# Expert tiles spread over all slots, down weights cast on the way in, and own tiles normalised first

**Trace summary.** One profiled execution on the slowest core, in us unless ns is written; L12 is line 12 of the kernel. 1 busy time (PEld: TensorE's weight loads), 2 busy tenths in 40 slices (PEclk: granted clock), 3 DMA queues, 4 the chain that ended last, 5 costly groups with the idle time before them and its releaser, 6 DMA issues.

```text
span 2476.4 us, 38732 instructions; the slowest of 8 cores (2445.3 to 2476.4 us)
## 1 busy us (share of the span) xinstructions
PE 1923.5 (78%) x11674; PEld 1011.4 (41%) x11833; DVE 1161.1 (47%) x1564; ACT 703.3 (28%) x1131; POOL 390.0 (16%) x603
## 2 busy tenths in 40 slices
PE   2689999768999789999887999177998999993000
PEld 2356464333444356474333445143444444441000
DVE  4554446443335453635652336733333333443565
ACT  5443233003325442322202224221222222221111
POOL 3100000011101100000011101022332333331111
PEclk9999978889999799986998999599999999997555
DMA  8499958999946699946999967368887788404998
GB/s 219 127 115 116 114 79 111 121 124 149 139 79 225 223 112 111 120 76 104 121 123 135 120 90 263 153 225 294 286 299 260 262 300 309 166 2 136 324 326 307
DMA packets 89941, 431.29 MB, mean 174 GB/s; under 512 B 19337, under 2 KB 23689, under 8 KB 68624
## 3 DMA queue, kind: packets, MB, share of 16 engines
q0 software_dynamic: 48848, 186.81, 49.2%
q1 hardware_dynamic: 40896, 241.99, 29.3%
HBM read 692.81 MB, written 192.41 MB: 357 GB/s over the span
## 4 chain that ended last, share of the span: by engine, by line
PE 65%; DMA 20%; DVE 6%; issue 5%; ACT 2%; SPq 1%; POOL 1%; DVEq 0%; ACTq 0%; POOLq 0%
PE bank L169 47%; PE bank L160 18%; DMA arena<-z_rows 7%; DVE arena L169 6%; DMA arena<-w_conv_in 5%; DMA arena<-xn_rows,arena 4%; DMA arena<-x 2%; DMA arena<-w_gate 2%; ACT arena L169 2%; SPq L169 1%; DMA x_rows<-arena 1%; DVEq L151 0%; POOL arena L169 0%; POOL z_rows L160 0%; DMA z_rows<-arena 0%
## 5 line engine op out<-in xcount | busy, mean ns | idle before, releaser
L169 PE MATMUL bank<-arena 128*128 128x512 bf16 (+4 forms) x7034 | 1269.0, 340 | 156.6 <-DVE arena L169 51.6
L169 PEld LDWEIGHTS bank<-arena 128*128 128x128 bf16 (+1 forms) x7128 | 650.4, 109 | 764.1 <-issue 276.7
L169 DVE TENSOR_TENSOR arena<-arena,bank 128x512 f32<-128x512 f32 (+2 forms) x407 | 290.3, 717 | 702.8 <-PE bank L160 321.2
L160 PE MATMUL bank<-arena 128*128 x2216 | 535.2, 382 | 30.3 <-issue 21.1
L160 PEld LDWEIGHTS bank<-arena 128*128 128x128 bf16 x2280 | 216.2, 98 | 271.2 <-issue 78.1
L169 ACT COPY arena<-bank 128x512 f32<-128x512 f32 (+2 forms) x251 | 141.0, 562 | 479.4 <-PE bank L169 239.0
L169 PE MATMUL bank<-ident_bf,arena 128*128 128x128 bf16 x1780 | 158.1, 236 | 125.4 <-DVE arena L169 47.7
L169 ACT ACTIVATE arena<-arena 128x1024 bf16<-128x1024 f32 (+3 forms) x162 | 143.6, 905 | 354.4 <-DVE arena L169 302.1
L169 DVE TENSOR_TENSOR arena<-bank,arena 128x512 f32<-128x512 f32 x258 | 171.6, 685 | 95.8 <-PE bank L169 56.0
L169 POOL DMA_DIRECT2D w_bf<-w_experts x96 | 50.8, 529 | 1016.3 <-PE bank L169 999.5
L169 PEld LDWEIGHTS bank<-ident_bf,arena 128*128 128x128 bf16 x1780 | 131.6, 106 | 187.3 <-issue 139.3
(11 more groups left out here) (49 smaller groups left out, 667.0 us busy)
## 6 DMA issues: line engine op xcount, KB each, us to landing
arena<-w_bf SPq DMA_DIRECT2D x95, 3072.0 KB
w_bf<-w_experts POOLq DMA_DIRECT2D x96, 1024.0 KB, 20.6
arena<-x SPq DMA_DIRECT2D x80, 512.0 KB, 7.0
arena<-z_rows SPq DMA_DIRECT2D x32, 1024.0 KB, 20.6
x_rows<-arena SPq DMA_DIRECT2D x32, 512.0 KB, 5.3
arena<-x_rows SPq DMA_DIRECT2D x32, 512.0 KB, 17.6
out<-arena SPq DMA_DIRECT2D x32, 512.0 KB, 16.5
arena<-w_qkv POOLq DMA_DIRECT2D x18, 512.0 KB, 21.5
```

What stands on the lines that cost most here:

```text
L160: ins = getattr(e, name)(*a, **{x: (v.fn() if x in late else v) for x, v in k.items()})
L169: ins = getattr(e, name)(*a, **k)
```

**Starting point.**

| what | before |
|---|---|
| time, median of 3 runs (lowest, highest) | 2489.25 us (2472.0, 2674.57) |
| time of the profiled execution | 2477.92 us |
| its span (slowest core), spans of the 8 cores | 2476.4 us, 2445.3 to 2476.4 |
| granted clock of the cores | 0.886 to 0.893 |
| PE / DVE / ACT / POOL busy | 78% / 47% / 28% / 16% |
| chain of waits by engine: PE, DMA, DVE, issue | 65%, 20%, 6%, 5% |
| opening norms up to the barrier | 0 to 99 us |
| first unit, second unit (from the chain of waits) | to about 867 us, to about 1545 us |
| router | 1545 to 1616 us, PE busy 19.25 us, DVE busy 52.58 us |
| experts, 95 slots | 1616 to 2258 us |
| final sum and norm | 2258 to 2476 us, DMA share 0.94 |

**Task.**

```python
h = rmsnorm(x, norm_mix_g)
proj = h @ w_in                                   # 6656 columns
q, k, v, bg, cg, xin, gate_logits = jnp.split(proj, split_at, axis=-1)
y_a = dilated_attention_mixer(q, k, v) @ w_attn_out   # 3 groups of 4 heads, (window, dilation) (128,1) (512,4) (2048,16)
y_b = short_conv_mixer(bg, cg, xin, conv_w) @ w_conv_out
gates = jax.nn.sigmoid(gate_logits + b_gate).reshape(B, S, 2, D)
x = x + (gates[:, :, 0] * y_a + gates[:, :, 1] * y_b) @ w_out
h2 = rmsnorm(x, norm_ffn_g)
# hierarchical_moe: top-1 of 4 groups, then top-2 of its 8 experts, with gate weights
for e in range(32):
    hid = jax.nn.silu(t @ w1[e]) * (t @ w3[e])
    out = out + combine[:, e:e + 1] * (hid @ w2[e])   # two nonzero weights a token
x = x + out
return rmsnorm(x, norm_final_g)
```

**Patch.** Five things are done. (1) In the first unit the 16 own tiles and the two halo tiles beside them are normalised first, with the query projections of group 0 among them; the other 14 halo tiles are normalised between the K and V projections of group 0, the barrier is gone, and V waits only for the blocks of `hT` that it reads. (2) A norm is split into three steps (statistics, scaling, transpose) with other work between them, and in the interleaved norms the next load of x follows the scaling. (3) Only w1 and w3 are cast ahead (64 transfers in place of 96, none during the gates); w2 is loaded as f32 under the experts and cast by the transfer (`ring_cast`, on POOL's queue), one slot behind the load of w1 and w3. (4) The live slots are spread evenly over the 95: the n-th live tile goes to slot n * 95 / live, and the empty slots lie between. (5) Six buffers in place of four for gathered rows and for results, with gathers issued five slots ahead in place of three, and ring loads of w1 and w3 six in place of five.

```diff
-        def norm_fin(src_ap, src_bufs, gcol, dst_ap, dst_buf, xn_ap, xn_buf, si, pbank, on_dve=False):
+        def norm_scale(src_ap, src_bufs, xn_ap, xn_buf, si, on_dve=False):
             st = b_stat[si % 64]
             cc = stat_c[:, si % 64:si % 64 + 1]
             if on_dve:
@@ -327,21 +334,23 @@
             else:
                 S.op("act", lambda e: e.activation(out=xn_ap, in_=src_ap, func=AF.Identity, scale=cc),
                      reads=src_bufs + [st], writes=[xn_buf])
+
+        def norm_trans(gcol, dst_ap, dst_buf, xn_ap, xn_buf, pbank, gbuf):
             pt = bank_bf(pbank)
             S.op("pe", [lambda e, c=c: e.transpose(out=pt[:, c, :], in_=xn_ap[:, c * 128:(c + 1) * 128], identity=ident_bf[:, :])
                         for c in range(8)], reads=[xn_buf, b_ident], writes=[pb[pbank]])
             S.op("dve", lambda e: e.tensor_tensor(out=dst_ap, in0=pt[:, :, :], in1=gcol[:, :].unsqueeze(2).to_broadcast([128, 8, 128]), op=ALU.mult),
-                 reads=[pb[pbank], b_const], writes=[dst_buf])
+                 reads=[pb[pbank], gbuf], writes=[dst_buf])
...
-            if pc[0] >= 3 * NE:
+            if pc[0] >= 2 * NE:
                 return
             S._wait("pool", (S.esem["pe"], S.ecnt["pe"]))
-            while n > 0 and pc[0] < 3 * NE:
-                ex, j = divmod(pc[0], 3)
+            while n > 0 and pc[0] < 2 * NE:
+                ex, j = divmod(pc[0], 2)
                 pc[0] += 1
                 n -= 1
                 js = slice(j * 4096, (j + 1) * 4096)
...
+                if i < self.n:
+                    k, m = i % len(self.xts), i % len(self.xns)
+                    norm_scale(self.xts[k], [self.bxt[k]], self.xns[m], self.bxn[m], self.si0 + i, on_dve=self.dve_odd and i % 2 == 1)
+
+            def trans(self, i):
+                m = i % len(self.xns)
+                c = hcol(self.u, self.order[i] * 128)
+                norm_trans(g1col, hT[:, :, c:c + 128], b_hT[c // 512], self.xns[m], self.bxn[m], self.banks[i % len(self.banks)], b_g1)
...
             if u == 0:
-                p1 = P1(0, 0, NT_EXT, [view(128 * KB + i * 4 * KB, [128, D], F32) for i in range(NXS)], b_xt,
-                        [view(96 * KB + i * 2 * KB, [128, D], BF16) for i in range(4)], b_xn, view(104 * KB, [128, D], BF16), (0, 1, 2, 3), 0, True)
+                b_q = Buf("q")
+                own = list(range(8, 24)) + [7, 24]
+                halo = [t for i in range(7) for t in (6 - i, 25 + i)]
+                p1 = P1(0, own + halo, [view(128 * KB + i * 4 * KB, [128, D], F32) for i in range(NXS)], b_xt,
+                        [view(184 * KB + i * 2 * KB, [128, D], BF16) for i in range(4)], b_xn, view(192 * KB, [128, D], BF16), (0, 1, 2, 3), 0, True)
+                S.dma("sp", lambda e: e.dma_start(out=g1col[:, :], in_=g1_d[:, :]), writes=[b_g1], sembuf=b_g1)
                 for t in range(NXS - 1):
                     p1.dma(t)
+                S.op("dve", lambda e: e.memset(ones_sq[:, :], 1.0), writes=[b_rc2])
+                zero_q(b_q)
+                for t in range(3):
+                    p1.stat(t)
+                p1.scale(0)
+                for t in range(len(own)):
+                    p1.stat(t + 3)
+                    p1.scale(t + 1)
+                    p1.dma(t + NXS - 1)
+                    p1.trans(t)
+                    if t == 0:
+                        S._wait("pool", (S.esem["pe"], S.ecnt["pe"]))
+                        load_qkv(0)
                     if t == 3:
                         load_consts()
-                S.op("dve", lambda e: e.memset(ones_sq[:, :], 1.0), writes=[b_rc2])
-                b_q0 = Buf("q")
-                zero_q(b_q0)
-                for t in range(2):
-                    p1.stat(t)
-                for t in range(NT_EXT):
-                    p1.dma(t + NXS - 1)
-                    p1.stat(t + 2)
-                    p1.fin(t)
-                    if t == 8:
-                        S._wait("pool", (S.esem["pe"], S.ecnt["pe"]))
-                        load_qkv(0)
-                S.barrier()
+                    if t % 4 == 1 and t > 4:
+                        for c in range(2):
+                            q_block(b_wqkv, c, t // 4 - 1, 4 + (t // 4 * 2 + c) % 4)
+                p1.banks = (4, 5)
                 S.op("dve", [lambda e: e.tensor_copy(out=Lb[:, :], in_=rc[:, 0:128]), lambda e: e.tensor_copy(out=iob[:, :], in_=rc[:, 128:256])],
...
+            nh = [18]
+
+            def halo_tile(frac):
+                while u == 0 and nh[0] < NT_EXT and nh[0] - 18 < 14 * frac:
+                    i = nh[0]
+                    nh[0] += 1
+                    p1.stat(i + 3)
+                    p1.scale(i + 1)
+                    p1.dma(i + NXS - 1)
+                    p1.trans(i)
+                    if nh[0] == NT_EXT:
+                        inherit(b_acc_od, b_xt)
+                        inherit(b_wcv[0], b_xn + [b_sq])
+                        inherit(b_wcv[1], b_xn + [b_sq])
...
+                        if u > 0 or g > 0:
+                            q_block(bw, c, tb, pbi % 4)
+                            pbi += 1
...
+                    for ib, (e0, kn) in enumerate(kblocks):
+                        if g == 0:
+                            halo_tile((c * len(kblocks) + ib + 1) / 18.0)
...
+                    hb = set()
...
-                    S.op("pe", fns, reads=[bw[2]] + b_hT, writes=[pb[bk]])
+                    S.op("pe", fns, reads=[bw[2]] + [b_hT[i] for i in sorted(hb)], writes=[pb[bk]])
...
-                if it % 2 == 1:
+                if it % 3 == 2:
                     precast(1)
...
-                    if tb == 1 or (tb == 3 and dcol < 4):
-                        precast(1)
...
                         if it4 % 3 == 0:
                             p1.stat(it4 // 3)
+                        if it4 % 3 == 1:
+                            p1.scale(it4 // 3)
+                            p1.dma(it4 // 3 + 3)
                         if it4 % 3 == 2:
-                            p1.fin(it4 // 3)
-                            p1.dma(it4 // 3 + 3)
+                            p1.trans(it4 // 3)
...
                     if ot % 2 == 0:
                         p1.stat(ot // 2)
+                        p1.scale(ot // 2)
+                        p1.dma(ot // 2 + 4)
                     else:
-                        p1.fin(ot // 2)
-                        p1.dma(ot // 2 + 4)
+                        p1.trans(ot // 2)
...
-        NXG = 4
+        NXG = 6
...
+        b_ringd = [Buf("ringd%d" % i, bar=False) for i in range(RING)]
+
+        def ring_regs(e, pre, j):
+            return (S.reg(e, pre + "_e", tab_i[j:j + 1, 0:1], NE - 1), S.reg(e, pre + "_s", tab_i[j:j + 1, 2:3], (RING - 1) * WB, 1024),
+                    S.reg(e, pre + "_c", tab_i[j:j + 1, 3:4], 1))
+
         def ring_load(j):
             def go(e):
-                regs["ld"] = (S.reg(e, "ld_e", tab_i[j:j + 1, 0:1], NE - 1), S.reg(e, "ld_s", tab_i[j:j + 1, 2:3], (RING - 1) * WB, 1024),
-                              S.reg(e, "ld_c", tab_i[j:j + 1, 3:4], 1) if j > 0 else None)
+                regs["ld"] = ring_regs(e, "ld", j)
             S.run("sp", go, reads=[b_tab])
-            S.dma("sp", lambda e: e.dma_start(out=Late(lambda: ring_at(regs["ld"][1], 0, WROW)),
+            S.dma("sp", lambda e: e.dma_start(out=Late(lambda: ring_at(regs["ld"][1], 0, WAHEAD)),
                                               in_=Late(lambda: wb_d[bass.ds(regs["ld"][0], 1)].rearrange("a p n -> p (a n)")),
                                               cond=Late(lambda: regs["ld"][2])),
                   reads=[b_wb], writes=[b_ring[j % RING]], sembuf=b_ring[j % RING])
+
+        def ring_cast(j):
+            def go(e):
+                regs["dl"] = ring_regs(e, "dl", j)
+            S.run("pool", go, reads=[b_tab])
+            S.dma("pool", lambda e: e.dma_start(out=Late(lambda: ring_at(regs["dl"][1], WAHEAD, WROW - WAHEAD)),
+                                                in_=Late(lambda: wexp_d[bass.ds(regs["dl"][0], 1)][:, :, WAHEAD:].rearrange("a p n -> p (a n)")),
+                                                cond=Late(lambda: regs["dl"][2])),
...
-        dv(lambda e: e.tensor_scalar(out=ge, in0=ends, scalar1=pcol, scalar2=None, op0=ALU.is_le))
-        dv(lambda e: e.tensor_scalar(out=gm1, in0=ends, scalar1=1.0, scalar2=pcol, op0=ALU.add, op1=ALU.is_le))
+        dv(lambda e: e.reciprocal(out=spr[:, 0:1], in_=epx[cur][:, 15 + NE:16 + NE]))
+        dv(lambda e: e.tensor_scalar(out=spr[:, 1:2], in0=spr[:, 0:1], scalar1=NSLOT_T / 128.0, scalar2=None, op0=ALU.mult))
+        dv(lambda e: e.tensor_scalar(out=spr[:, 0:1], in0=spr[:, 0:1], scalar1=float(NSLOT_T), scalar2=None, op0=ALU.mult))
+        dv(lambda e: e.tensor_scalar(out=Ji, in0=iota[:, 0:NTK], scalar1=spr[:, 0:1], scalar2=0.25, op0=ALU.mult, op1=ALU.add))
+        dv(lambda e: e.tensor_copy(out=Jf, in_=Ji))
+        for i, pc_ in ((0, pcol), (1, rc[:, 308:309])):
```

(89 more changed lines are left out.)

**After the run.** Faster: a run takes 4.8% less time than it did.

| | before | after |
|---|---|---|
| time, median of 4 runs | 2480.62 us | 2353.56 us |
| lowest, highest | 2462.12, 2674.57 | 2348.8, 2626.01 |
| ratio after / before, 95% interval | | 0.9515 (0.9475 to 0.9555) |
| span of the profiled core | 2476.4 us | 2350.5 us |
| spans of the 8 cores | 2445.3 to 2476.4 | 2329.3 to 2350.5 |

What follows compares the result with a forecast made beforehand. TensorE was taken to set the pace after the opening, transfers only the opening and final sum. Savings of 22 + 10 + 18 + 20 less 4 gave 66 us from about 2480: 2414 us, range 2372 to 2468 us.

Steps and rivals of the forecast that it cites:

- fewer casts in the units: Both units: with 32 of 96 casts gone, shorter TensorE waits may return 10 us over both.
- what sets the pace in both units: Both units, after the opening: TensorE sets the pace, not transfers; no size of its own.
- Norms in three steps: Units: splitting scale from transpose, and an earlier x load, should return 18 us.
- Opening: Opening and g=0 projections: K and V need only 18 of 32 tiles first; 147 becomes 125 us, 22 saved.
- Experts: Experts: spreading and five gathers ahead attack 30 us idle in the first stretch; 20 us saved.
- the transfer side: Experts: 32 MB moved over add 112 us to some 430, a share of 0.87 of 620 us: tight, not over.
- prices: Experts' transfers: a megabyte costs 6.5 us on the software queue and 3.0 us on the hardware queue.
- The feared end: Experts: a cast costs twice the queue's mean, transfers bind at 750 us; 2542 us in all; slower had chance 0.06.
- Router: Router: some 12 small VectorE operations are added, 4 us lost.

**Why the prediction was wrong: right in direction, but half the gain was missed in the convolution stages.**

The forecast was 2414 us (2372 to 2468), 66 us saved; measured were 2353.56 us, and 125.9 us between the profiled spans. The direction was right, the size was not, and one term holds nearly all of the error: 10 us for fewer casts in the units, where the stages concerned gave 61.2 us.

**The main cause: fewer casts in the convolution stages, where transfers and not TensorE set the time.** The casts are the background transfers of 1 MB that turn expert weights from f32 to bf16 in DRAM while the units run, 96 before and 64 after. The forecast named TensorE as what sets the pace in both units and allowed 10 us over both for fewer casts. This is the step that failed: in the convolution stages TensorE stood waiting for transfers. The two convolution stages shrank from 177.1 to 146.3 us and from 166.5 to 136.1 us, 61.2 us together. In the first of them TensorE waited 17.8 us for w_gate and 15.0 us for w_conv_in before, in the second 17.5 and 13.4 us, 63.7 us in all; after, 0.5 us was left. Over the eight cores these waits were 54.4 to 66.1 us before and at most 0.5 us after. Before, the DMA share was 1.01 and 1.00; after, 0.82 and 0.73. The software queue (packets, MB, share of 16 engines' span) in the first convolution stage, before and after:

```profile
q0 software_dynamic: 3891, 21.53, 97.5%
...
q0 software_dynamic: 3251, 17.14, 78.8%
```

Each convolution stage has 12 casts before and 8 after, and the change touches nothing else in it. The first load in it, w_out, landed after 29.7 and 30.2 us before and 28.7 and 29.0 us after, so what the queue held at the start hardly differed. The first stage runs from the load of w_out to the first sigmoid of the gates, and on the eight cores it was 171.9 to 179.4 us before and 142.2 to 146.3 us after: no core of one kernel comes near a core of the other. That the casts are the cause is read from traces; the changed kernel with the casts put back was not measured.

How it works can be read in the landings. Transfers of the first unit's convolution, by kind, in the kernel before (KB each, median us from issue to landing; the windows' edges let 13 casts in):

```profile
w_bf<-w_experts POOLq DMA_DIRECT2D x13, 1024.0 KB, 20.9
arena<-w_conv_in POOLq DMA_DIRECT2D x4, 768.0 KB, 28.1
...
arena<-w_gate POOLq DMA_DIRECT2D x3, 512.0 KB, 22.6
```

And after:

```profile
w_bf<-w_experts POOLq DMA_DIRECT2D x8, 1024.0 KB, 11.4
arena<-w_conv_in POOLq DMA_DIRECT2D x5, 768.0 KB, 14.9
...
arena<-w_gate POOLq DMA_DIRECT2D x3, 512.0 KB, 13.3
```

All of these come from POOL's one queue, in f32 from DRAM and cast on the way. The order of issue hardly differs: before, each w_conv_in load inside the stage is issued right behind a cast, after, two of four. POOL's timeline before (start, length, operation, idle time and releaser):

```profile
412.70 0.53 POOL L169 DMA_DIRECT2D w_bf<-w_experts  x1 [9.83 <-PE bank L169]
413.22 0.55 POOL L169 DMA_DIRECT2D arena<-w_conv_in  x1
...
433.84 0.52 POOL L169 DMA_DIRECT2D w_bf<-w_experts  x1 [9.83 <-PE bank L169]
434.36 0.55 POOL L169 DMA_DIRECT2D arena<-w_conv_in  x1
```

and after:

```profile
418.59 0.52 POOL L170 DMA_DIRECT2D w_bf<-w_experts  x1 [15.44 <-PE bank L170]
419.12 0.55 POOL L170 DMA_DIRECT2D arena<-w_conv_in  x1
434.12 0.53 POOL L170 DMA_DIRECT2D w_bf<-w_experts  x1 [14.46 <-PE bank L170]
434.64 0.54 POOL L170 DMA_DIRECT2D arena<-w_conv_in  x1
```

The loads at 413.22 and 434.36 us before landed after 30.3 and 32.8 us, the ones at 419.12 and 434.64 us after landed after 14.8 and 14.9 us. So standing behind one cast is not what hurts; what hurts is a landing time longer than the lead, the time from issue to need. The load of 413.22 us was issued 20 us before TensorE was done with what stood ahead of it (at 433.3 us), and TensorE waited out the rest of the 30.3 us:

```profile
443.65 0.56 PE L169 MATMUL bank<-arena 128*128 128x2 bf16 x16 [10.35 <-DMA arena<-w_conv_in]
```

Before, 12 casts are issued from 402.34 to 537.50 us, one in 12.3 us; after, 8 from 386.66 to 498.21 us, one in 15.9 us. POOL issues each behind a point of TensorE's work, so TensorE's waits slow the casts down too: two casts before that no wait separates stand 10.4 us apart. After, from the third cast on, a cast lands in 10.6 to 11.7 us and the queue runs empty between them. Before, with weight loads in the same queue, 12.3 us is not enough: the share stays at 1.0, and casts take 18.2 to 29.5 us to land. Which counts more, how many casts there are in all or how many fall in this stage, is open.

The wait for w_gate, 17.8 us before and the longest of all, has a further reason. The load belongs to the bundle of the gates' second column and TensorE does not need it yet, but the barrier at the end of the convolution waits for every transfer except the casts ahead. It was issued at 528.70 us and landed 25.9 us later, and the chain of waits runs through it. After, the same load takes 13.3 us from 484.24 us and is in before the barrier. The granted clock of the stage was 0.96 in place of 0.90 (0.73 in the last 37 us before, which hold the wait for w_gate), both a mix of the levels 1.2 and 2.4 GHz. TensorE's busy time fell from 142.22 to 139.76 us with it; the other 28.3 us of the stage's 30.8 are idle time.

The numbers for the right term were at hand. The list of waits in the kernel before that gives 17.8 us for w_gate has 15.0 us for w_conv_in beside it, the second unit repeats both, and the sum of 63.7 us is close to the 61.2 us measured. The error was to use one wait of these four and then to discount it. The stretch from 375 to 545 us had stood at a DMA share of 0.95, and this was not used either.

**A stage that had the casts and did not suffer.** In the second unit's gates stage 12 casts went away and the time did not move: 166.7 us before, 167.4 us after, with TensorE busy for 165.78 us of it before. Its DMA share fell from 0.89 to 0.23. The 0.89 is an average, and most of the stage stood as full as the convolution did (columns as in the views by stage):

```profile
1350.00:1400.00 50.00, 49.79 (x229) 22.69 (x232) 20.02 (x30) 13.74 (x20) 7.47 (x14) 1.00 1.02 120
```

The weight loads landed late here too, those of w_gate after 21.9 to 31.7 us. But they are asked for about two columns of 21 us ahead, and TensorE waited for none. The full queue cost nothing here, because the lead was longer than the landing, so the loss per cast is no constant of the kernel; the average of 61.2 us over the 32 casts taken away would mislead.

**Norms in three steps: right mechanism, 18 us forecast, 25.3 us measured.** The first unit's gates stage holds both the casts and eight interleaved norms. Before, TensorE waited for ScalarE there 15.7 us in 8 waits, one a tile, the longest 2.0; after there is no such wait. A tile of the kernel before (timeline, the scaling is the activation with stat_c, the transposes are those with ident_bf):

```profile
590.71 0.69 ACT L169 ACTIVATE arena<-bank,bgate 128x512 f32<-128x512 f32 x1 [0.93 <-PE bank L169]
...
591.30 1.14 ACT L169 ACTIVATE arena<-arena,stat_c 128x1024 bf16<-128x1024 f32 x1
...
592.58 0.61 PE L169 MATMUL bank<-ident_bf,arena 128*128 128x128 bf16 x8 [1.97 <-ACT arena L169]
```

The wait of 1.97 us is the last sigmoid of the iteration and the scaling behind it, which keep ScalarE busy from 590.71 to 592.44 us, and no transfer is in it. After:

```profile
529.07 1.14 ACT L170 ACTIVATE arena<-arena,stat_c 128x1024 bf16<-128x1024 f32 x1
...
533.40 0.61 PE L170 MATMUL bank<-ident_bf,arena 128*128 128x128 bf16 x8
```

The scaling now ends 3 us ahead of the transposes, which start with no idle time. Of the 25.3 us, 18.0 are idle time of TensorE (206.60 - 185.01 before, 181.30 - 177.68 after) and 7.3 are its busy time, at a granted clock of 0.99 in place of 0.95. The rival, that the casts which left this stage made it faster, has the second unit against it, but the kernel that would part the two was not measured. The part of this term in the output projection did not come: the 16 second norms there keep scaling and transposes back to back in the changed kernel too, TensorE waited for ScalarE 10.7 us before and 14.5 us after, and the stretch from the first store of rows to the second unit's convolution went from 374.2 to 374.9 us.

**Opening: 22 us forecast, 25.8 us measured.** With own tiles first and halo tiles among the K and V projections, the attention begins at 120.9 in place of 146.7 us. TensorE's idle time in it fell from 70.5 to 42.2 us, and the DMA share rose from 0.70 to 0.89. The attention behind it became 3.4 us longer.

**Experts: 20 us forecast, 17.8 us measured.** They took 617.6 in place of 635.4 us. The forecast of the transfer side held closely: it added 112 us of transfer time for the casts and put the share at 0.87; measured are 0.87 of 617.6 us, 537 us, against 0.68 of 635.4 us, 432 us, so 105 us more. Its prices held too: 6.5 us a MB was put on the software queue, where 32.0 MB more took 206 us more (21.8% of 635.4 us to 55.8% of 617.6 us), 6.4 us a MB; 3.0 us was put on the hardware queue, where 32.5 MB less took 100 us less, 3.1 us a MB. The feared end, casts at twice the software queue's price and transfers that set the pace of the experts at 750 us, did not come, because the price was the forecast one and not twice it. Transfers (columns as in the views by stage) before, in 1619.8:1800, 1800:2140 and 2140:2255.2:

```profile
1619.80:1800.00 180.20, 151.07 (x862) 75.49 (x880) 62.35 (x77) 43.53 (x77) 51.79 (x51) 0.94 0.83 286
1800.00:2140.00 340.00, 317.73 (x1864) 159.22 (x1898) 133.50 (x159) 86.89 (x157) 107.11 (x105) 0.99 0.82 283
2140.00:2255.20 115.20, 107.61 (x634) 53.92 (x643) 44.80 (x54) 31.04 (x56) 34.75 (x35) 1.00 0.04 10
```

After:

```profile
1515.40:1660.00 144.60, 123.58 (x719) 61.46 (x720) 51.91 (x65) 35.76 (x63) 49.17 (x64) 0.94 0.95 260
1660.00:2133.00 473.00, 452.14 (x2703) 225.98 (x2701) 188.22 (x226) 125.64 (x227) 164.54 (x218) 1.00 0.85 234
```

The last 115.2 us had a share of 0.04 before, room that the spread opens to the transfers. With live slots first, 537 us of transfer time would have had to go into some 520 us. That comparison is an estimate from the two traces; spreading, the casts and the deeper buffers were not run one by one. TensorE's waits for gathers fell from 29.9 us in 8 to 15.8 us in 2. Of these, 8.9 us are the wait for the first gather, in both kernels, and 6.8 us are that for one gather which landed after 31.3 us in the first stretch, where the DMA share was 0.95; so behind the first gather 21.0 us became 6.8. The Trainium skill, "DMA: Bandwidth & Descriptors", section "SWDGE vs HWDGE vs iDMA", says that a cast during a transfer can only be issued from GpSimd, and that only one software queue is allocated. Both traces agree in that every cast, gather and scatter is in q0's 186.81 MB, so moving casts under the experts sets them beside the gathers.

**Router: 4 us lost as forecast, 3.1 us measured.** VectorE's busy time there went from 45.79 to 48.42 us for the extra small operations.

**What to carry to other kernels.**

Read the DMA share of each stage beside the waits of the engine that is busiest there. Here a share of 1.0 went with TensorE busy 80% of a stage that 4 casts fewer made 30.8 us shorter, and a share of 1.02 with TensorE busy 99.6% of a stretch in a stage that 12 casts fewer did not change. What parts the two, as read from the traces, is whether a load lands later than its lead allows. Where the busiest engine waits for transfers, add up all such waits of the stage, in every repetition of it, before any discount. Weight loads that share a queue with background work, and loads that a barrier includes though nobody needs them yet, are where the cost shows, as waits that name the load and not the background work.

**What the runs showed of the hardware that was not expected.**

A cast of 2 MB of f32 in DRAM to 1 MB of bf16 in DRAM landed after 10.6 to 11.7 us where one was issued in 15.9 us (18.2 and 13.7 us for the first two of the stage, around the 2 MB load of w_out), and after 18.2 to 29.5 us where one was issued in 12.3 us, weight loads between them in both cases. The median landing time went from 11.4 to 20.9 us for 1.3 times the rate, which is what a queue at its capacity looks like. During that time the 16 DMA engines showed a share of 1.00 while 122 to 131 GB/s were counted; in the final stage, with plain loads and stores, a share of 0.93 went with 306 to 314 GB/s. Part of this gap is in the counting: the profile counts a cast at its bf16 size (1024 KB for one that reads 2048 KB), so the read side of the 122 to 131 GB/s is some 244 to 262 GB/s, an estimate from the sizes. A full share of the DMA engines therefore says little of bytes until the kind of transfer is known.
